# Reordering the second block of a two-block transformer kernel: four engine programs written in a new order

## The chip, the cores and the metric

One Trainium2 chip; the program runs on all 8 of its cores (two dies of four). Each core works out its own 128 tokens of the output, and carries the 128 tokens before them along where the second block needs them; no core waits for another. The metric is the device time in microseconds of the slowest core.

## The reference

Two transformer blocks on a sequence of 1024 tokens (and 16 meta tokens in the first), width 1024, all in float32. The change lies wholly in the second block:

```python
def second_block(x, mem, ...):
    h = rms_norm_2(x, pre_norm_g)
    proj = h @ w_in                                   # 1024 -> 2816
    a_u, a_v, sq, sk, sv, mq, z = split(proj)         # 512, 512, 256, 128, 128, 256, 1024
    y_a = chunked_spatial_gating(gelu(a_u), gelu(a_v), v_norm_g, v_norm_b, w_spatial, b_spatial)
    y_b = sliding_window_attention(sq, sk, sv, attn_sinks, rel_bias)     # window 128, 4 heads of 64
    mkv = rms_norm_2(mem, mem_norm_g) @ w_mem_kv      # 256 memory rows
    y_c = memory_cross_attention(mq, mk, mv)          # 4 heads of 64
    y = concat([y_a, y_b, y_c]) * silu(z)
    return x + rms_norm_2(y @ w_out, post_norm_g)
```

## The kernel before, in words

**Products in three parts.** Every float32 matrix is split in two parts, high (a cast to the format fp32r) and low (what the cast lost), and every product is three matmuls: high by high, high by low, low by high (`three`, L606). The weights come as panels of 128 x 1024 values (512 KB). A panel passes through four steps: SyncE issues its DMA into a raw place (`load`, L537); ScalarE casts it to the high part (`high`, L1037); the low part is a subtraction of 128 x 1024 values, which belongs to GpSimd (four instructions of 128 x 256, L2074) or VectorE (one instruction, L1427, `low`), by `low_by_vector`; TensorE then uses it.

**Who waits for whom.** There are eight raw places in the second block, so the load of panel p waits until the low part of panel p - 8 is done. A cast waits for its load and for its place of high and low parts: four places up to the panel `sv`, six from `av` 0 on, so it waits until TensorE is done with the panel four, or six, before it. GpSimd and VectorE take their low parts strictly in the order of the panels. The calls `prepare(p)` and `ahead(key)` in the programs of ScalarE and VectorE say where in their order the casts and the low parts up to panel p stand; each engine runs its program in order, so an instruction that waits holds up all behind it. GpSimd's program is only the loop over its low parts, with one multiply of 128 x 1024 (`x2_tok`, L2084) behind the low part of `z` 6.

**The second block.** Behind the last tile of the MLP (`dn`) come, in TensorE's order: `mv` (values of the memory rows), the column sums of squares (L922), eight transposes of the result (L929), then the panels in the order sk, sm 0-3, sv, av 0-3, au 0-3, z 0-7, wout 0 1 4 5 2 3 6 7. `sk` and `sv` are `columns` tiles (24 matmuls of 256 columns); sm, av, au, z and wout are `tokens` tiles: each panel is one chunk, six matmuls of 512 columns that add to one PSUM bank of 128 x 512. Between them stand the small ones: the transposes `sn` and `st`, the logits of the two attentions (`logits2`, 12 matmuls of 64 rows by 256 columns each), transposes of the weights p (`pt2_full`, 8 for each attention), the products with the values (`values2`, 24 matmuls of 64 columns each), the spatial product (12 matmuls of 128 columns), and the transposes of the gated result (`gated_turned`, 4 for each half).

**The other engines there.** ScalarE: casts, exponentials (L1377), Gelu (L1385, L1390), the high parts of p (L1394), a square root (L1398), Silu (L1405), the high part of yt (L1408); a change of function may need a table load. VectorE: the maxima (L1954 to L1966), the reciprocal of the sums (L1972), layer statistics and normalisation of the gating branch (L1978 to L2004), low parts of p (L1995), scaling of the two attention results (L2013), the gated products (L2018, L2023), the low part of yt (L2026), and at the end the second norm and the residual (L2032 to L2047).

**The order before** on TensorE: av 0, av 1, both logits, av 2, av 3, st, au 0-3, both sets of transposes of p, z 0-3, both `values2` at a stretch, the spatial product, z 4, z 5, gated_turned(0), z 6, z 7, wout 0 and 1, gated_turned(1), wout 4 and 5, wout 2 and 3, wout 6 and 7. The low parts are shared 15 to 15; VectorE has sm 0, sm 2, av 1, av 3, au 1, au 2, au 3, and the odd ones of z and wout.

Of the kernel before, what the change touches and what calls it, by code (L numbers as in the profile page):

```python
# [12 lines left out]
ALU = mybir.AluOpType  # L13
# [7 lines left out]
P = 128  # L21
# [93 lines left out]
TILES += [("sk", 0), ("sm", 0), ("sv", 0), ("sn", 0), ("av", 0), ("st", 0), ("au", 0), ("z", 0), ("z", 1), ("wout", 0), ("wout", 1)]  # L115
# [56 lines left out]

def low_by_vector(p):
    kind, m = PANELS[p]
    return kind == "up" or (kind, m) in (("sm", 0), ("sm", 2)) or kind in ("wo", "dn", "av", "au", "z", "wout") and m % 2 == 1 or (kind, m) == ("au", 2)
# [45 lines left out]
def build(nc, I, out, rb_scratch):  # L221
    with ExitStack() as ctx:
# [304 lines left out]
        with nc.Block() as block:  # L527
# [50 lines left out]
            def _(pe):  # L578
# [340 lines left out]
                memory_values(0)  # L919
# [12 lines left out]


                x2n = (x2n_hi, x2n_lo)
                columns(("sk", 0), x2n, 0, OWN, ready=xnlo_done)
                tokens(("sm", 0), x2n, P, BANK, 2)
# [22 lines left out]

                tokens(("av", 0), x2n, P, BANK, 2, range(0, 2))  # L960
                logits2(0)
                logits2(1)
                tokens(("av", 0), x2n, P, BANK, 2, range(2, 4))

                b = open_tile(("st", 0))
# [1230 lines left out]
```

## Time and profile before

| What | Value |
|---|---|
| Time, median of 3 runs | 705.48 us (658.17 to 705.86) |
| Profiled execution, its own time | 653.12 us |
| Its spans, 8 cores | 647.5 to 651.1 us |
| Slowest core of it | core 4, 651.1 us |
| TensorE busy on core 4 | 606.3 us (93%) |
| VectorE, ScalarE, GpSimd busy | 450.8, 388.3, 421.6 us |
| Last matmul of `dn` to the end of the span | 563 to 651.1 us |

The profiled execution's own time is 2.0 us more than the span of its slowest core, which is what lies around the span. Times of rows are microseconds from the start of the span, on core 4 unless another is named.

### The profile page before, as it was taken

The page shows a single profiled execution, that of the slowest core. Times are in us where ns is not written, and L with a number is a line of the kernel's source. Part 1 is how long each engine was busy: PE and PEld are TensorE (multiplying, and loading weights), DVE is VectorE, ACT ScalarE, POOL GpSimd, SP SyncE. Part 2 cuts the span into 40 slices and gives each one's busy share as a digit, 9 for nine tenths or more (in the row PEclk, how much of TensorE's full clock was granted, in tenths as well). Part 3 has the DMA queues.
Part 4 walks back from the last instruction along what each step waited for, and adds up shares of the span by engine and source line. Part 5 has one row for each costly group of instructions (what it writes and reads, how often), then busy time and mean ns, then how long its engine had stood idle before and what let it go on. Part 6 is the DMA issues. An engine that isn't in the chain of part 4 may idle for free.

```text
span 651.1 us, 12155 instructions; the slowest of 8 cores (647.5 to 651.1 us)
## 1 busy us (share of the span) xinstructions
PE 606.3 (93%) x4632; PEld 571.0 (88%) x4632; DVE 450.8 (69%) x828; ACT 388.3 (60%) x644; POOL 421.6 (65%) x521
## 2 busy tenths in 40 slices
PE   1989989999999999999999999999999999987895
PEld 1889989899998989888999999999999999975774
DVE  2772899999888999885487765665665344446873
ACT  3773866677897645765566653544444644467762
POOL 1445899989998958313874755745654555674684
PEclk9989999999999999999999999999999999999979
DMA  8723244455667332205354487639954455545620
GB/s 237 268 69 128 65 130 130 132 160 166 172 186 237 117 127 65 66 0 163 109 176 147 149 222 249 220 122 269 308 178 159 167 192 182 188 152 208 227 97 33
DMA packets 29009, 103.69 MB, mean 159 GB/s; under 512 B 3332, under 2 KB 3976, under 8 KB 28824
## 3 DMA queue, kind: packets, MB, share of 16 engines
q1 hardware_dynamic: 28056, 99.72, 48.9%
q10 hardware_dynamic: 896, 3.21, 1.5%
q8 instruction: 37, 0.61, 0.4%
q14 instruction: 20, 0.16, 0.1%
HBM read 102.38 MB, written 0.53 MB: 158 GB/s over the span
## 4 chain that ended last, share of the span: by engine, by line
PE 43%; DVE 10%; POOL 6%; ACT 5%; DMA 3%; issue 3%; POOLq 0%; SPq 0%; DVEq 0%; ACTq 0%
PE ps L606 41%; POOL ring_lo L2074 4%; ACT ring_hi L1037 2%; DMA raw<-in_panels 2%; DVE logit L1761 2%; DMA raw_more<-in_panels 1%; POOL more_lo L2074 1%; PE ps L798 1%; DVE pt_lo L1783 1%; DVE logit L1778 1%; ACT p L1377 0%; ACT more_hi L1037 0%; ACT tested L1229 0%; DVE prior L1732 0%; DVE vn_s L1998 0%
## 5 line engine op out<-in xcount | busy, mean ns | idle before, releaser
L2074 POOL TENSOR_TENSOR ring_lo<-raw,ring_hi 128x256 fp32r<-128x256 f32 (+1 forms) x376 | 314.9, 872 | 144.8 <-ACT ring_hi L1037 144.7
L1037 ACT CAST ring_hi<-raw 128x1024 fp32r<-128x1024 f32 (+1 forms) x127 | 131.2, 1039 | 41.9 <-PE ps L606 29.8
L606 PE MATMUL ps<-xo_hi,ring_hi 128*128 128x256 f32 (+1 forms) x344 | 99.1, 288 | 3.7 <-POOL ring_lo L2074 2.4
L606 PE MATMUL ps<-hn_hi,ring_hi 128*128 128x256 f32 x352 | 100.4, 285 | 0.7 <-POOL ring_lo L2074 0.7
L606 PE MATMUL ps<-hn_lo,ring_hi 128*128 128x256 f32 x352 | 99.6, 283 | 0.0
L606 PE MATMUL ps<-hn_hi,ring_lo 128*128 128x256 f32 x352 | 99.6, 283 | 0.0
L606 PE MATMUL ps<-xo_lo,ring_hi 128*128 128x256 f32 (+1 forms) x344 | 97.0, 282 | 0.0
L606 PE MATMUL ps<-xo_hi,ring_lo 128*128 128x256 f32 (+1 forms) x344 | 96.9, 282 | 0.0
L2074 POOL TENSOR_TENSOR ring_lo<-raw_more,ring_hi 128x256 fp32r<-128x256 f32 (+1 forms) x72 | 57.6, 832 | 43.0 <-ACT ring_hi L1037 43.0
L606 PEld LDWEIGHTS ps<-xo_hi,ring_hi 128*128 128x128 f32 x344 | 64.8, 188 | 8.6 <-issue 4.8
L606 PEld LDWEIGHTS ps<-hn_hi,ring_hi 128*128 128x128 f32 x352 | 67.5, 192 | 2.0 <-POOL ring_lo L2074 1.1
L606 PEld LDWEIGHTS ps<-hn_lo,ring_hi 128*128 128x128 f32 x352 | 67.6, 192 | 0.2 <-issue 0.2
L606 PEld LDWEIGHTS ps<-hn_hi,ring_lo 128*128 128x128 f32 x352 | 67.5, 192 | 0.0
L606 PEld LDWEIGHTS ps<-xo_lo,ring_hi 128*128 128x128 f32 x344 | 64.8, 188 | 0.2
L606 PEld LDWEIGHTS ps<-xo_hi,ring_lo 128*128 128x128 f32 x344 | 64.9, 189 | 0.0
L606 PE MATMUL ps<-a_hi,ring_hi 128*128 128x256 f32 x176 | 49.8, 283 | 0.0
L606 PE MATMUL ps<-a_lo,ring_hi 128*128 128x256 f32 x176 | 49.8, 283 | 0.0
L606 PE MATMUL ps<-a_hi,ring_lo 128*128 128x256 f32 x176 | 49.8, 283 | 0.0
L1427 DVE TENSOR_TENSOR ring_lo<-raw,ring_hi 128x1024 fp32r<-128x1024 f32 (+1 forms) x33 | 43.3, 1311 | 9.2 <-ACT ring_hi L1037 8.9
L1037 ACT CAST ring_hi<-raw_more 128x1024 fp32r<-128x1024 f32 (+1 forms) x33 | 33.3, 1021 | 19.9 <-PE ps L606 14.4
L1229 ACT ACTIVATE tested<-signed_s,cand 128x1040 f32<-128x1040 f32 x31 | 36.0, 1163 | 11.8 <-DVE cand L1689 11.3
L1676 DVE TENSOR_SCALAR_CACHE_REDUCE tested<-signed_s,cand,rank 128x912 f32<-128x912 f32 x31 | 37.9, 1221 | 1.2 <-DVE br_lo L1595 0.2
(430 smaller groups left out, 1683.4 us busy)
## 6 DMA issues: line engine op xcount, KB each, us to landing
raw<-in_panels SPq DMA_DIRECT2D x137, 512.0 KB, 4.3
raw_more<-in_panels SPq DMA_DIRECT2D x33, 512.0 KB, 4.5
x_rows<-in_x_rot ACTq DMA_DIRECT2D x4, 512.0 KB, 13.9
x_rows<-in_x_rot SPq DMA_DIRECT2D x4, 512.0 KB, 13.8
rows<-in_rows SPq DMA_DIRECT2D x1, 1538.0 KB, 10.5
raw_more<-in_panels SPq DMA_DIRECT2D x4, 384.0 KB, 3.4
raw<-in_panels SPq DMA_DIRECT2D x4, 384.0 KB, 3.5
mem_rows<-in_mem SPq DMA_DIRECT2D x2, 512.0 KB, 5.8
```

What stands on the lines that cost most here:

```text
L606: mm = pe.matmul(out_, a[x], b[y], start=first and i == 0, stop=last and i == 2)
L798: mm = pe.transpose(ps[0:k, n % 2, P * h:P * h + P], logit[:, g % 2, h, P * r:P * r + k], ident[:, :])
L1037: act.copy(w_parts(p)[0], raw_of(p)).then_inc(whi_done, 1)
L1229: act.activation(part(tested, 1), part(signed_s, 1), ACT.Sign, bias=of(cand, 1), accum_out=of(count, 1)).then_inc(lead_done, 1)
L1427: dve.tensor_tensor(lo, raw_of(p), hi, ALU.subtract).then_inc(wlo_dve, 1)
L1676: dve.tensor_scalar(part(tested, 0), part(signed_s, 0), of(cand, 0), of(rank, 0), ALU.is_lt, ALU.add, accum_out=of(count, 0)).then_inc(cou ...
L1761: o = dve.tensor_tensor_reduce(logit[:, g % 2, h, 0:main], flat(logits_bank(n), main), score[:, SC_AT[b]:SC_AT[b] + main], 1.0, SENT, ALU. ...
L1778: dve.tensor_scalar(logit[:, g % 2, h, 0:nk], logit[:, g % 2, h, 0:nk], inv_sum[:, g % 2, h:h + 1], None, ALU.mult).then_inc(prob_done, 1)
L1783: dve.tensor_tensor(pt_lo[0:k, n % 3, :], ps[0:k, n % 2, :], pt_hi[0:k, n % 3, :], ALU.subtract).then_inc(ptlo_done, 1)
L2074: o = pool.tensor_tensor(lo[:, wide * j:wide * j + wide], src[:, wide * j:wide * j + wide], hi[:, wide * j:wide * j + wide], ALU.subtract)
```

## The change

Nothing is computed differently. Four things change:

- **TensorE's order.** The st transposes move in front of av 1; the logits stand between av 0 and av 1 (first attention) and av 2 and av 3 (second); the first attention's transposes of p stand before au 3, the second's after it; each `values2` is cut into two halves of 12 matmuls, and the four halves stand behind z 0, z 1, z 2 and z 3; the spatial product stands behind z 4; gated_turned(0) behind z 6.
- **Who makes the low parts.** VectorE now has sm 1, sm 3, sv, av 1, av 2, av 3, z 0, z 1, z 3, z 4, wout 0, 1, 3, 6, 7, and GpSimd sk, sm 0, sm 2, av 0, au 0-3, z 2, z 5, z 6, z 7, wout 2, 4, 5: again 15 to 15.
- **Where the casts and low parts stand** in the programs of ScalarE and VectorE: mostly one or more panels earlier, written out panel by panel.
- **Small moves**: the high part of sv stands before the exponentials, the high and low parts of p in pairs, both scalings L2013 together; the bank order follows from `st` standing before `av` in `TILES`.

The diff, cut to its core (helpers that only wrap what stood there before are left out: `turned2`, `spatial`, `weights2`, `turned_high2`, `gate2`, `gated_high`, `turned_low2`, `values_scaled`, `gated2`, `gated_low`):

```diff
-TILES += [("sk", 0), ("sm", 0), ("sv", 0), ("sn", 0), ("av", 0), ("st", 0), ("au", 0), ("z", 0), ("z", 1), ("wout", 0), ("wout", 1)]
+TILES += [("sk", 0), ("sm", 0), ("sv", 0), ("sn", 0), ("st", 0), ("av", 0), ("au", 0), ("z", 0), ("z", 1), ("wout", 0), ("wout", 1)]
+LATE_LOW_DVE = {("sm", 1), ("sm", 3), ("sv", 0), ("av", 1), ("av", 2), ("av", 3), ("z", 0), ("z", 1), ("z", 3), ("z", 4), ("wout", 0), ("wout", 1), ("wout", 3), ("wout", 6), ("wout", 7)}
 def low_by_vector(p):
     kind, m = PANELS[p]
-    return kind == "up" or (kind, m) in (("sm", 0), ("sm", 2)) or kind in ("wo", "dn", "av", "au", "z", "wout") and m % 2 == 1 or (kind, m) == ("au", 2)
+    return kind == "up" or kind in ("wo", "dn") and m % 2 == 1 or (kind, m) in LATE_LOW_DVE
...
@@ TensorE @@
+                tokens(("av", 0), x2n, P, BANK, 2, (0,))
+                b = open_tile(("st", 0))
+                pe.wait_ge(*dve_has(("sv", 0)))
+                for t in range(2):
+                    mm = pe.transpose(ps[:, b, P * t:P * t + P], lin_f[:, 1, P * t:P * t + P], ident[:, :])
+                mm.then_inc(lin_full, 1)
+                logits2(0)
+                tokens(("av", 0), x2n, P, BANK, 2, (1, 2))
+                logits2(1)
+                tokens(("av", 0), x2n, P, BANK, 2, (3,))
+                tokens(("au", 0), x2n, P, BANK, 2, (0, 1, 2))
+                turned2(0)
+                tokens(("au", 0), x2n, P, BANK, 2, (3,))
+                turned2(1)
+                tokens(("z", 0), x2n, P, BANK, 2, (0,))
+                values2(0, (0,))
+                tokens(("z", 0), x2n, P, BANK, 2, (1,))
+                values2(0, (1,))
+                tokens(("z", 0), x2n, P, BANK, 2, (2,))
+                values2(1, (0,))
+                tokens(("z", 0), x2n, P, BANK, 2, (3,))
+                values2(1, (1,))
+                tokens(("z", 1), x2n, P, BANK, 2, (0,))
+                spatial((0, 1))
+                spatial((2, 3))
+                tokens(("z", 1), x2n, P, BANK, 2, (1, 2))
                 gated_turned(0)
+                tokens(("z", 1), x2n, P, BANK, 2, (3,))
                 pe.wait_ge(ytlo_done, 1)
...
@@ ScalarE, the order after (lines of products and activations shortened) @@
+                prepare(PANEL_AT["sm", 1])
+                act.wait_ge(stat_full, 2)
...
+                prepare(PANEL_AT["sm", 2])
+                act.wait_ge(x2_full, 1)
...
+                prepare(PANEL_AT["sm", 3])
...
+                prepare(PANEL_AT["av", 3])
...
+                prepare(PANEL_AT["au", 0])
...
+                prepare(PANEL_AT["au", 2])
...
+                prepare(PANEL_AT["z", 0])
+                weights2(0)
+                prepare(PANEL_AT["z", 2])
+                weights2(1)
+                prepare(PANEL_AT["z", 3])
...
+                turned_high2(0)
+                turned_high2(1)
...
+                prepare(PANEL_AT["z", 5])
...
+                turned_high2(2)
+                turned_high2(3)
...
+                prepare(PANEL_AT["wout", 0])
...
+                prepare(PANEL_AT["wout", 4])
+                gate2(0)
+                prepare(PANEL_AT["wout", 5])
+                gated_high(0)
+                prepare(PANEL_AT["wout", 3])
+                gate2(1)
+                prepare(PANEL_AT["wout", 6])
+                gated_high(1)
                 prepare(PANEL_AT["wout", 7])
...
@@ VectorE, the order after @@
+                prepare(PANEL_AT["sm", 1])
...
+                prepare(PANEL_AT["sm", 3])
...
+                prepare(PANEL_AT["sv", 0])
...
+                prepare(PANEL_AT["av", 2])
...
+                prepare(PANEL_AT["av", 3])
...
+                prepare(PANEL_AT["z", 3])
...
+                turned_low2(0)
+                turned_low2(1)
...
+                prepare(PANEL_AT["z", 4])
+                turned_low2(2)
+                turned_low2(3)
...
+                values_scaled(0)
+                values_scaled(1)
+                prepare(PANEL_AT["wout", 0])
...
+                gated2(0)
+                gated_low(0)
+                prepare(PANEL_AT["wout", 1])
+                gated2(1)
+                gated_low(1)
+                prepare(PANEL_AT["wout", 7])
```

## Rows read from the trace of the kernel before

**Rows 1.** The page: its first line and its first part

```profile
span 651.1 us, 12155 instructions; the slowest of 8 cores (647.5 to 651.1 us)
...
PE 606.3 (93%) x4632; PEld 571.0 (88%) x4632; DVE 450.8 (69%) x828; ACT 388.3 (60%) x644; POOL 421.6 (65%) x521
```

**Rows 2.** Core 4 by stretches: length, busy (instructions) of engines, clock, DMA

```profile
614.40:619.00 4.60, 4.60 (x43) 4.56 (x41) 3.62 (x8) 3.33 (x4) 0.66 (x1) 1.00 0.86 321
619.00:623.00 4.00, 4.00 (x21) 4.00 (x21) 1.10 (x6) 3.99 (x5) 2.78 (x5) 0.52 0.38 131
623.00:627.00 4.00, 4.00 (x13) 3.15 (x13) 3.81 (x6) 1.05 (x1) 4.00 (x4) 0.63 0.37 131
...
563.00:645.50 82.50, 69.95 (x395) 58.39 (x393) 52.29 (x75) 51.06 (x81) 55.11 (x62) 0.96 0.44 150
```

**Rows 3.** What TensorE waited for from 563 to 646 us: total, times, longest

```profile
PE ps L606 <- POOL ring_lo L2074: 5.9, 5, 1.7
PE ps L606 <- DVE ring_lo L1427: 2.0, 2, 1.9
PE ps L606 <- POOL more_lo L2074: 1.6, 2, 1.3
PE ps L606 <- DVE more_lo L1427: 1.5, 1, 1.5
PE ps L922 <- DVE acc_f L1908: 1.4, 1, 1.4
```

**Rows 4.** The chain that ended last, from 545 us on: start, length, what

```profile
569.53 5.76 PE ps L606 x48
...
594.39 1.56 ACT p L1377 x7
...
623.02 2.33 POOL x_tok L2084
625.34 4.22 POOL ring_lo L2074 x4
629.57 5.19 POOL more_lo L2074 x4
...
639.63 5.77 PE ps L606 x24
```

**Rows 5.** Stretches of core 4 early in the kernel

```profile
39.00:41.00 2.00, 0.06 (x2) 0.01 (x1) 1.67 (x3) 1.91 (x4) 1.12 (x2) 1.00 0.02 4
...
43.00:45.00 2.00, 2.00 (x11) 2.00 (x11) 1.21 (x3) 0.82 (x3) 2.00 (x4) 0.50 0.74 262
```

**Rows 6.** GpSimd in order of time: start, busy, instruction, count, [idle before]

```profile
571.38 2.83 POOL L2074 TENSOR_TENSOR ring_lo<-raw,ring_hi 128x256 fp32r<-128x256 f32 x4 [4.28 <-ACT ring_hi L1037]
...
589.72 2.82 POOL L2074 TENSOR_TENSOR ring_lo<-raw,ring_hi 128x256 fp32r<-128x256 f32 x4
603.98 7.55 POOL L2074 TENSOR_TENSOR ring_lo<-raw_more,ring_hi 128x256 fp32r<-128x256 f32 x8 [11.43 <-ACT ring_hi L1037]
...
634.72 7.54 POOL L2074 TENSOR_TENSOR ring_lo<-raw,ring_hi 128x256 fp32r<-128x256 f32 x8
```

**Rows 7.** VectorE in order of time

```profile
576.56 1.22 DVE L1427 TENSOR_TENSOR ring_lo<-raw,ring_hi 128x1024 fp32r<-128x1024 f32 x1
...
591.10 1.23 DVE L1954 SCALAR_TENSOR_TENSOR ps<-ps,bias 128x1024 f32<-128x1024 f32 x1 [2.90 <-PE ps L606]
...
610.81 2.50 DVE L1998 TENSOR_SCALAR vn_s<-av_s,bag,small 128x128 f32<-128x128 f32 x4
...
632.42 1.76 DVE L1427 TENSOR_TENSOR more_lo<-raw,more_hi 128x1024 fp32r<-128x1024 f32 x1
```

**Rows 8.** ScalarE in order of time

```profile
609.28 1.28 ACT L1398 ACT_TABLE_LOAD   x1
...
620.04 2.94 ACT L1037 CAST ring_hi<-raw_more 128x1024 fp32r<-128x1024 f32 x3
```

**Rows 9.** DMA issues from 540 to 640 us: count, size, median us to landing

```profile
raw<-in_panels SPq DMA_DIRECT2D x16, 512.0 KB, 4.5
```

More of the change, by code:

```diff
@@ new lines, in spatial, with gated_turned @@
+                def spatial(gs):
+                    pe.wait_ge(vnlo_done, 1)
+                    pe.wait_ge(wsplo_done, 1)
+                    pe.wait_ge(p2lo_done, 4)
+                    for g in gs:
+                        mm = three(ps[:, 5, P * g:P * g + P], [a[:, g, :] for a in (wt_hi, wt_lo)], [a[:, P * g:P * g + P] for a in (vn_hi, vn_lo)], True, True)
+                    if gs[-1] == 3:
+                        mm.then_inc(sp_full, 1)
+                def gated_turned(h):
+                    pe.wait_ge(yz_done, h + 1)
+                    for c in range(4):
+                        mm = pe.transpose(ps[:, 5 - h, P * c:P * c + P], y_tok[:, BANK * h + P * c:BANK * h + P * c + P], ident[:, :])
+                    mm.then_inc(yt_full, 1)
@@ L994, in _ @@
-                values2(0)
-                values2(1)
-                pe.wait_ge(vnlo_done, 1)
-                pe.wait_ge(wsplo_done, 1)
-                pe.wait_ge(p2lo_done, 4)
-                for g in range(4):
-                    mm = three(ps[:, 5, P * g:P * g + P], [a[:, g, :] for a in (wt_hi, wt_lo)], [a[:, P * g:P * g + P] for a in (vn_hi, vn_lo)], True, True)
-                mm.then_inc(sp_full, 1)
-                def gated_turned(h):
-                    pe.wait_ge(yz_done, h + 1)
-                    for c in range(4):
-                        mm = pe.transpose(ps[:, 5 - h, P * c:P * c + P], y_tok[:, BANK * h + P * c:BANK * h + P * c + P], ident[:, :])
-                    mm.then_inc(yt_full, 1)
@@ L1022, in _ @@
+                tokens(("wout", 1), yt, 0, BANK, 2, (2, 3))
             @block.scalar
@@ new lines, in _ @@
+                act.activation(root_f[:, OWN + 1:OWN + 2], ps[:, 4, OWN + 1:OWN + 2], ACT.Sqrt, bias=eps[:, 0:1]).then_inc(frt_done, 1)
+                prepare(PANEL_AT["sm", 2])
+                act.wait_ge(x2_full, 1)
+                act.wait_ge(scale_done, 1)
+                for h in range(2):
+                    act.activation(x2_tok[:, BANK * h:BANK * h + BANK], ps[:, 6 + h, :], ACT.Copy, scale=scale_f[:, OWN + 1:OWN + 2]).then_inc(x2_copied, 1)
+                prepare(PANEL_AT["sm", 3])
@@ new lines, in _ @@
+                for r in range(2):
+                    b = tile(("mv", r))
+                    act.copy(mv_hi[:, r, :], ps[:, b, 0:MEM]).then_inc(act_read, 1)
+                prepare(PANEL_AT["av", 3])
+                b = tile(("sm", 0))
+                act.activation(qm_tok[:, :], ps[:, b, :], ACT.Copy, scale=scale_f[:, OWN:OWN + 1]).then_inc(act_read, 1)
+                prepare(PANEL_AT["au", 0])
+                act.wait_ge(*dve_has(("sk", 0)))
+                act.copy(sk_hi[:, :], lin_f[:, 0, :]).then_inc(linhi_done, 1)
@@ L1930, in row_of @@
                     return rows[:, a:a + n]
-                for r in range(2):
-                    less_high(("mv", r), mv_lo[:, r, :], mv_hi[:, r, :], ps[:, bank_of(("mv", r)), 0:MEM])
-                dve.wait_ge(scale_done, 1)
                 def scaled(n, key):
@@ new lines, in _ @@
+                lg = [ps[:, 4 + 2 * kind:6 + 2 * kind, :].rearrange("p u (m k) -> p (u m) k", m=2) for kind in range(2)]
+                sinks = row_of("attn_sinks_2")
+                prepare(PANEL_AT["sm", 1])
+                dve.wait_ge(frt_done, 3)
+                dve.reciprocal(scale_f[:, 0:OWN + 2], root_f[:, 0:OWN + 2]).then_inc(scale_done, 1)
+                prepare(PANEL_AT["sm", 3])
+                for r in range(2):
+                    less_high(("mv", r), mv_lo[:, r, :], mv_hi[:, r, :], ps[:, bank_of(("mv", r)), 0:MEM])
```

196 lines of the change are left out of this document (73 added, 123 removed).

## The prediction, made before the kernel was built

> **What bounds the kernel now.** I read the page first: TensorE is busy 93% of a span of 651.1 us [rows 1], so only stretches where it stands still or runs at a low clock can give time back. Then I read the stretches of the slowest core. Up to 563 us the change touches nothing. From 563 us to TensorE's last matmul at 645.4 us TensorE is busy 69.95 of 82.5 us [rows 2], so it stands still for 12.5 us. The list of waits says on what [rows 3]: 1.4 us on the column sums (`acc_f`), which the change leaves alone, and 11.0 us on low parts of weight panels, 7.5 us of it on GpSimd and 3.5 us on VectorE. Second, the granted clock: it is 1.00 up to 619 us, then 0.52 for 4 us and 0.63 for 4 us [rows 2]. These are 4 x 0.48 + 4 x 0.37 = 3.4 us of work lost at the lower of the two levels, 1.2 GHz. TensorE was busy through the whole stretch before that fall (4.60 of 4.60 us, 43 instructions), with the products of 64 columns. Last the chain of waits: from 623 us on it lies on GpSimd, low part after low part, until TensorE starts its last 24 matmuls at 639.63 us [rows 4]. So the end of the kernel hangs on GpSimd's queue, not on TensorE.
>
> What a perfect order could reach: 11.0 us of waits and 3.4 us of clock, 14.4 us. TensorE's last matmul would end at 645.4 - 14.4 = 631.0 us. I call this the floor. 5.7 us of tail (the second norm, the output) follow in either case, as nothing in it is changed.
>
> **The change part by part.** No instruction is added or taken away; what moves is order, and who makes which low part.
>
> *Prices.* A chunk (six matmuls of 512 columns) takes 5.77 / 4 = 1.44 us, a `columns` tile 5.76 / 2 = 2.88 us [rows 4]. A GpSimd low part takes 2.83 us with VectorE quiet [rows 6], and 5.19 us when VectorE makes two low parts and a product meanwhile [rows 4]. One of VectorE's takes 1.22 us alone and 1.76 beside GpSimd [rows 7]. Two GpSimd panels took 7.54 us while two VectorE low parts ran [rows 6]: 7.54 - 2 x 2.83 = 1.9, so each VectorE low part puts 0.95 us on GpSimd's queue; I count 1.0. Where VectorE read PSUM for one operand (591.10 [rows 7]), the GpSimd low part at 589.72 us kept its 2.82 us [rows 6]; so only VectorE operations with both operands in SBUF cost GpSimd time. The Trainium skill, SBUF — State Buffer, section Who interferes with whom, states that: "A DVE instruction with two SBUF inputs contends with a GpSimd instruction that reads SBUF", and that the second to start fully blocks. The trace agrees on who disturbs whom; by full blocking a low part would add its whole 1.22 us instead of 0.95, and the sum below would come out some 3 us later.
>
> *sm and sv.* sm 0 and sm 1 are cast before ScalarE waits for the column sums, where it stood idle; behind them are queued only the three square roots, which need the sums anyway. The 48 matmuls of the second half of `mv` and of `sk` run from 569.53 us for 5.76 us [rows 4]. The cast of sm 2 now stands before the copies to `x2_tok` and waits until `mv` is through (572.4 us), that of sm 3 until `sk` is (575.3 us): the copies to `x2_tok`, `mv_hi` and then `qm_tok` queue behind, and none is needed before 582 us. sm 0 and sm 1 have their low parts before 572 us, sm 2 (572.4 + 1.0 + 2.8) at 576.2 and sm 3 (575.3 + 1.0 + 1.2) at 577.5, each before its turn, so TensorE runs through: 575.3 + 4 x 1.44 + 2.9 = 584.0 us for the end of sv. Then sn, av 0, st, logits, av 1, av 2, logits, av 3 (the small ones 0.5, 1.0 and 0.8 us) end at 592.1 us; TensorE stood for 3.5 us on VectorE in this part before.
>
> *GpSimd, first half.* The cast of sv waits for sm 0's place, until 575.3 + 1.4 = 576.8 us, and that of av 0 follows, so GpSimd can start av 0 at 578.9 us. Six low parts then stand in a row (av 0, au 0 to 3, z 2). Beside them VectorE makes six (av 1 to 3, z 0, z 1, z 3). au 3 is ready at 578.9 + 5 x 2.83 + 5 x 1.0 = 598.1 us, z 2 at 601.9. TensorE has au 0 to 2 and the transposes behind it at 597.4, so it waits 0.7 us for au 3 and is done with it at 599.6 us.
>
> *ScalarE, the exponentials and casts.* After z 0 (590.5 us) it never stands: table load 1.28 [rows 8], four exponentials 1.9 (seven of their eight instructions 1.56, [rows 4]), casts of z 1 and z 2, four exponentials 1.8, z 3, two high parts of p with the small exponential 1.3, table and Gelu 1.9, z 4 and z 5. Casts take 2.94 / 3 = 0.98 us [rows 8]. Together 13.1 us: the cast of z 5 ends at 603.6 us. Loads do not hold it: they land 4.5 us after their issue [rows 9], and that of z 4, for one, is issued when au 0's low part is done, 588 us, for a cast at 602.
>
> *Small products between chunks.* TensorE goes z 0, half, z 1, half, and so on. The first half needs the low parts of p at 601.9 us, and TensorE gets there at 602.0. The halves end at 611.5 us. I price the clock's fall at nothing in this part: the 64-column products no longer stand together, each 1.3 us of them is followed by 1.4 us of full chunks. The normalised `vn` takes VectorE 2.5 us [rows 7] and two more passes of 1.1 us from 607.1 on; with the low part it is ready at 613.5, so the spatial product waits 0.7 us. gated_turned(0) waits 1.8 us more, since VectorE has the scaling, wout 0's low part and two products in front of it. These waits cost nothing at the end, as what follows is later.
>
> *GpSimd, second half: the path that sets the end.* z 5 starts at 603.6 us. Up to wout 2 stand six low parts (z 5, 6, 7, wout 4, 5, 2) and the multiply of `x2_tok` (2.3 us, [rows 4]): 6 x 2.83 + 2.4 = 19.4 us. VectorE meanwhile makes z 4, wout 0, 1, 3 and 6 (5 x 1.0) and five passes of 512 elements from SBUF at 0.5 (2.7): 27.1 us, and 0.3 for hand-overs. wout 2 is ready at 631.0 us. TensorE has done wout 5 at 627.7 and stands 3.3 us. Then four chunks: 631.0 + 5.8 = 636.8 us against 645.4. Before, the same four chunks (24 matmuls) started at 639.63 us, behind the same low part [rows 4]. That is a gain of 8.6 us.
>
> **The sum.** 653.12 us (the profiled execution, 2.0 us around its span of 651.1) less 8.6 is 644.5 us. The median of the three runs shown, 705.48 us, lies 52 us above the profiled execution; no row shows where these would go, and the change does not touch them. The lowest run, 658.17, lies 5 us above it, and I let the range reach for that. Bounds of the unknown cost, GpSimd beside VectorE: at 2.83 us each without a loss, wout 2 is ready at 623, TensorE's own work decides, and it ends at the floor: 653.12 - 14.4 = 638.7 us. At the other end see the second rival.
>
> **The rivals.**
>
> *TensorE decides.* If VectorE's passes mostly fall beside the places where GpSimd stands anyway, wout 2 comes before 626.5 us and the gain is 13 us or more: 638.7 to 640. For it: GpSimd stood for 11.4 us at 604 us before [rows 6], slack is there. Against it: two panels took 7.54 and 7.55 us [rows 6] whenever VectorE was at work.
>
> *GpSimd becomes the bound and the kernel is slower.* The place: twelve low parts in a nearly unbroken row from 578.9 us to wout 2. In my sum one takes (631.0 - 578.9 - 2.4 - 1.8) / 12 = 4.0 us. If it is more than (639.6 - 578.9 - 4.2) / 12 = 4.7 us, wout 2 comes so late that the last matmul is past 645.4. At the 5.2 us of [rows 4] the row ends at 645.5 us, TensorE at 651.3, and the time is 659.0 us. For it: VectorE now has its low parts next to GpSimd's nearly everywhere. Against it: 5.2 was one panel among several of 2.8 to 4.2.
>
> *The clock falls by idleness.* Early in the kernel TensorE stood nearly 2 us (busy 0.06 of 2.00) and was then granted 0.50 while busy all the time [rows 5]. In my forecast it stands 3.3 us before wout 2. A fall there would make the last chunks run at 1.2 GHz; a loss like that of [rows 2] costs 1.7 to 3.4 us: 646.2 to 647.9. The Trainium skill, TensorE: Matmul & The Clock Gate, section What's actually happening, has the clock set by how busy the engine was, with the low level after idleness; by that rule alone the fall at 619 us, after 4.6 us without a pause, would have had its cause in the waits before it, and this rival is the likelier.
>
> *The change doesn't do what it says.* Casts and low parts stand further ahead, but an in-order engine that waits early holds up what follows (sm 2 and sm 3 on ScalarE, z 3 on VectorE, which waits some 2.5 us for its cast). If the waits only move and the low clock stays too, the time is 650 to 655 us.
>
> **How the numbers follow.** Forecast as reckoned, 641 to 647 us: 0.47. Clock falls by idleness, or GpSimd takes 4.2 us rather than 4.0, 646 to 650: 0.19. TensorE decides, below 640: 0.17. Waits only move, 650 to 655: 0.12. Slower, 656 and more: 0.05. 2% of 653.12 us is 13.1 us, about what a measurement of this kernel can tell from no change. Only the case in which TensorE decides passes it. So faster 0.17, same 0.47 + 0.19 + 0.12 = 0.78, slower 0.05. The range goes from the floor, 638, to 656, which takes in the moved waits and the 5 us by which the lowest run lies above the profile.
>
> **What would show it right or wrong.** Right: the waits of TensorE from 563 us on fall from 12.5 to about 9 us, nearly all on GpSimd, with one over 2 us directly before wout 2, and none on av 1 or av 3; sv's products end near 584; no clock below 1.00 between 600 and 625 us; GpSimd's low parts last some 4 us from 579 on; the last matmul ends near 637. Wrong: a wait on ScalarE's casts in the chain (places or loads come free too late), a low clock among the halves of the values' products, or low parts of p that come more than 1 us after TensorE.

## The result, and the profile after

| What | Before | After |
|---|---|---|
| Time, median of 5 runs each | 658.17 us (653.35 to 705.86) | 647.44 us (646.48 to 689.53) |
| Ratio, after to before | | 0.987, 95% interval 0.984 to 0.990 |
| The profiled execution, its own time | 653.12 us | 647.44 us |
| Its spans, 8 cores | 647.5 to 651.1 us | 639.2 to 645.3 us |
| The tail, median of the 8 cores | 82.15 us | 74.7 us |

The change makes the kernel faster by 1.3%. The forecast was 644.5 us (638 to 656) and "same" within 2%. The ratio leaves out executions in which one die ran at a lower clock.

Because the untouched first part ends anywhere between 559 and 572 us, depending on core and execution, I measure the second block by itself: the **tail** runs from VectorE's last addition of `dn` to the start of ScalarE's last square of the output (`o_junk`). It was 82.05 to 82.21 us on the eight cores before, and 74.7 to 74.8 after, but for one core with 73.1. The forecast gain was 8.6 us; by the tail it is 7.4. Core 4 began the tail 1.4 us later in the profile of after (last addition at 564.79 us, before at 563.37), so 1.4 us is to be added to every forecast moment. The changed kernel has three lines more, so L606 is now L609 and L2074 is L2111.

First the page of the changed kernel. TensorE's busy time is what it was (606.2 us against 606.3 [rows 1]), in a span 5.8 us shorter. So the time was won from standing still and from the clock, not from work.

```profile
span 645.3 us, 12158 instructions; the slowest of 8 cores (639.2 to 645.3 us)
...
PE 606.2 (94%) x4632; PEld 570.5 (88%) x4632; DVE 455.1 (71%) x828; ACT 388.3 (60%) x644; POOL 428.4 (66%) x521
```

Then core 4 of the changed kernel by stretches, with the columns of [rows 2]. The low clock at 619 to 627 us is gone: 1.00 from 600 to 632 us, all the small products among them. A new fall stands at 632 us, just behind the stretch in which TensorE did nothing.

```profile
600.00:625.00 25.00, 23.09 (x133) 18.76 (x133) 22.01 (x42) 20.06 (x27) 22.87 (x23) 1.00 0.58 190
...
630.00:632.00 2.00, 0.00 (x0) 0.00 (x0) 2.00 (x2) 0.09 (x1) 2.00 (x2) 1.00 0.00 0
632.00:636.00 4.00, 3.83 (x10) 3.05 (x11) 1.11 (x1) 0.00 (x0) 0.02 (x1) 0.57 0.00 0
```

The list of TensorE's waits of the changed kernel, core 4, 563 to 646 us, answers to [rows 3]. 12.4 us have become 6.9. The two largest groups of before (5.9 us on `ring_lo` of GpSimd in five pieces, 3.5 us on VectorE's low parts of panels) have shrunk to one piece of 2.4 us directly before `wout` 2.

```profile
PE ps L609 <- POOL ring_lo L2111: 2.4, 1, 2.4
PE ps L980 <- DVE acc_f L1937: 1.4, 1, 1.4
PE ps L609 <- POOL more_lo L2111: 1.2, 2, 0.9
PE ps L609 <- DVE vn_lo L2050: 0.7, 1, 0.7
PE ps L609 <- DVE p_lo L1964: 0.6, 1, 0.6
PE ps L972 <- DVE y_tok L1978: 0.6, 1, 0.6
```

The chain that ended last, same core (the answer to [rows 4]). From 609.53 us on it is GpSimd's queue without a gap, as before, until the last 24 matmuls. Those take 7.32 us where they took 5.77: here the new fall of the clock is paid.

```profile
609.53 3.33 POOL ring_lo L2111 x4
612.86 2.79 POOL x_tok L2121
615.65 4.20 POOL ring_lo L2111 x4
619.85 3.93 POOL more_lo L2111 x5
...
627.29 4.74 POOL ring_lo L2111 x4
632.03 0.14 issue
632.17 7.32 PE ps L609 x24
```

GpSimd in order of time, same core (columns as in [rows 6]). The row of twelve low parts begins with `av` 0 at 580.38 us and ends with `wout` 2. One lasts 2.81 us where VectorE does nothing that disturbs, and up to 5.20 where it does. The long gap of 11.43 us [rows 6] is gone.

```profile
580.38 5.20 POOL L2111 TENSOR_TENSOR more_lo<-raw_more,more_hi 128x256 fp32r<-128x256 f32 x4 [2.50 <-ACT more_hi L1052]
585.54 6.77 POOL L2111 TENSOR_TENSOR ring_lo<-raw,ring_hi 128x256 fp32r<-128x256 f32 x8
592.28 2.81 POOL L2111 TENSOR_TENSOR more_lo<-raw,more_hi 128x256 fp32r<-128x256 f32 x4
...
599.79 3.80 POOL L2111 TENSOR_TENSOR ring_lo<-raw_more,ring_hi 128x256 fp32r<-128x256 f32 x4
605.52 3.81 POOL L2111 TENSOR_TENSOR more_lo<-raw,more_hi 128x256 fp32r<-128x256 f32 x4 [1.92 <-ACT more_hi L1052]
...
627.26 4.77 POOL L2111 TENSOR_TENSOR ring_lo<-raw,ring_hi 128x256 fp32r<-128x256 f32 x4
```

VectorE in order of time, same core, four of its rows. GpSimd is busy beside all of them, and the price of that neighbourhood runs both ways: two operations of 128 x 4 last 0.59 and 0.67 us, and the low part of `vn` (128 x 512) takes 2.12 us, where it took 0.69 in the kernel before with GpSimd idle. The row of `z` 3 also shows the wait for its cast, 1.96 us.

```profile
591.06 0.59 DVE L2009 TENSOR_TENSOR small<-small,rows 128x4 f32<-128x4 f32 x1
591.68 0.67 DVE L2011 TENSOR_SCALAR small<-small 128x4 f32<-128x4 f32 x1
...
600.52 1.78 DVE L1456 TENSOR_TENSOR ring_lo<-raw,ring_hi 128x1024 fp32r<-128x1024 f32 x1 [1.96 <-ACT ring_hi L1052]
...
614.09 2.12 DVE L2050 TENSOR_TENSOR vn_lo<-vn_s,vn_hi 128x512 fp32r<-128x512 f32 x1 [0.69 <-ACT vn_hi L1429]
```

### The profile page after: what moved, and what is told of

It reads as the page before. It is cut to its first block, busy times and chain, and to the rows that moved or that the text cites. A ratio compares the mean times of both kernels' runs of the same rounds, so it can differ in the third digit from the quotient of the medians.

```text
span 645.3 us, 12158 instructions; the slowest of 8 cores (639.2 to 645.3 us)
## 1 busy us (share of the span) xinstructions
PE 606.2 (94%) x4632; PEld 570.5 (88%) x4632; DVE 455.1 (71%) x828; ACT 388.3 (60%) x644; POOL 428.4 (66%) x521
## 4 chain that ended last, share of the span: by engine, by line
PE 38%; DVE 11%; POOL 6%; ACT 6%; DMA 4%; issue 3%; SPq 1%; POOLq 0%; DVEq 0%; ACTq 0%
PE ps L609 36%; POOL ring_lo L2111 4%; DMA raw<-in_panels 3%; ACT ring_hi L1052 2%; DVE logit L1790 2%; POOL more_lo L2111 2%; DMA raw_more<-in_panels 1%; PE ps L801 1%; DVE pt_lo L1812 1%; ACT tested L1244 1%; DVE logit L1807 1%; DVE prior L1761 1%; ACT p L1368 0%; ACT more_hi L1052 0%; DVE score L1767 0%
## 5 line engine op out<-in xcount | busy, mean ns | idle before, releaser
L2111 POOL TENSOR_TENSOR ring_lo<-raw,ring_hi 128x256 fp32r<-128x256 f32 (+1 forms) x376 | 317.3, 878 | 136.3 <-ACT ring_hi L1052 136.2
L609 PE MATMUL ps<-xo_hi,ring_hi 128*128 128x256 f32 (+1 forms) x344 | 99.7, 290 | 3.7 <-POOL ring_lo L2111 2.4
L609 PE MATMUL ps<-hn_hi,ring_hi 128*128 128x256 f32 x352 | 100.5, 286 | 0.6 <-POOL ring_lo L2111 0.3
L609 PE MATMUL ps<-hn_lo,ring_hi 128*128 128x256 f32 x352 | 99.6, 283 | 0.0
L609 PE MATMUL ps<-hn_hi,ring_lo 128*128 128x256 f32 x352 | 99.6, 283 | 0.0
L609 PE MATMUL ps<-xo_lo,ring_hi 128*128 128x256 f32 (+1 forms) x344 | 97.5, 284 | 0.0
L609 PE MATMUL ps<-xo_hi,ring_lo 128*128 128x256 f32 (+1 forms) x344 | 97.3, 283 | 0.0
L609 PEld LDWEIGHTS ps<-xo_hi,ring_hi 128*128 128x128 f32 x344 | 65.3, 190 | 8.6 <-issue 4.8
L609 PEld LDWEIGHTS ps<-hn_hi,ring_hi 128*128 128x128 f32 x352 | 67.5, 192 | 2.2 <-issue 0.8
L2111 POOL TENSOR_TENSOR ring_lo<-raw_more,ring_hi 128x256 fp32r<-128x256 f32 (+1 forms) x60 | 48.2, 835 | 31.8 <-ACT ring_hi L1052 31.8
L609 PEld LDWEIGHTS ps<-hn_lo,ring_hi 128*128 128x128 f32 x352 | 67.5, 192 | 0.2 <-issue 0.2
L609 PEld LDWEIGHTS ps<-hn_hi,ring_lo 128*128 128x128 f32 x352 | 67.5, 192 | 0.0
L609 PEld LDWEIGHTS ps<-xo_lo,ring_hi 128*128 128x128 f32 x344 | 65.3, 190 | 0.2
L609 PEld LDWEIGHTS ps<-xo_hi,ring_lo 128*128 128x128 f32 x344 | 65.4, 190 | 0.0
L609 PE MATMUL ps<-a_hi,ring_hi 128*128 128x256 f32 x176 | 49.8, 283 | 0.0
L609 PE MATMUL ps<-a_lo,ring_hi 128*128 128x256 f32 x176 | 49.8, 283 | 0.0
L609 PE MATMUL ps<-a_hi,ring_lo 128*128 128x256 f32 x176 | 49.8, 283 | 0.0
L1582 DVE SCALAR_TENSOR_TENSOR score<-relu_s,w_tok,score 128x456 f32<-128x456 f32 (+2 forms) x40 | 34.9, 872 | 5.7 <-ACT relu_s L1173 2.3
```

Of the source, the lines that this page charges most:

```text
L609: mm = pe.matmul(out_, a[x], b[y], start=first and i == 0, stop=last and i == 2)
L1582: dve.scalar_tensor_tensor(out=score[:, a:a + w], in0=relu_s[:, r, 0:w], scalar=w_tok[:, blk, h:h + 1], in1=score[:, a:a + w], op0=ALU.mul ...
L2111: o = pool.tensor_tensor(lo[:, wide * j:wide * j + wide], src[:, wide * j:wide * j + wide], hi[:, wide * j:wide * j + wide], ALU.subtract)
```

## The experiments

My theory: GpSimd's queue sets the end; whatever adds or takes away time there moves the tail by as much; and the clock falls in the last wait. Rivals: TensorE's or VectorE's own work decides, or the gain lies in the small products and their clock. Eleven kernels were run. Every ratio is to the kernel before, on the same chip. "Tail" is the median of eight cores.

| Run | Based on | Tail, us | Ratio, 95% interval |
|---|---|---|---|
| multiply last | after | 70.4 | 0.976 (0.967 to 0.984) |
| values at a stretch | after | 72.7 | 0.982 (0.973 to 0.990) |
| wait filled | after | 73.1 | 0.983 (0.972 to 0.994) |
| GpSimd does more | after | 77.6 | 0.992 (0.988 to 0.997) |
| two operands more | after | 76.7 | 0.993 (0.990 to 0.996) |
| one operand more | after | 76.2 | 0.989 (0.984 to 0.994) |
| order alone | after | 76.1 (74.4 to 83.6) | 0.997 (0.993 to 1.002) |
| order alone, multiply last | after | 76.7 (73.7 to 83.6) | 0.990 (0.984 to 0.995) |
| share alone | before | 82.7 (81.1 to 85.3) | 1.004 (1.000 to 1.007) |
| multiply last | before | 80.25 | 0.997 (0.994 to 1.000) |
| values in halves | before | 83.15 | 1.000 (0.997 to 1.003) |

A tail is that of the profiled execution. It separates the versions more sharply than the time does, since the time carries the spread of the first part. The medians of the times behind the ratios are 646.8 us for the changed kernel, 643.1 for the multiply last, 647.3 for the values at a stretch and 647.5 for the wait filled. Of these three only the first is faster than the changed kernel by its time as well. The gains of the other two stand in the tail alone, as the intervals of their ratios take in the 0.987 of the changed kernel.

### The multiply of x2_tok behind the last low part (on the changed kernel)

```diff
-                    if PANELS[p] == ("z", 6):
+                    if PANELS[p] == ("wout", 2):
                         pool.wait_ge(x2_copied, 2)
```

> The multiply of x2_tok on GpSimd stands behind the low part of wout 2 instead of behind z 6; nothing else differs from the changed kernel. Theory (GpSimd's queue up to wout 2 sets the end, and the clock falls in the wait before it): wout 2 is ready 2.4 to 2.8 us sooner, TensorE's wait of 2.4 us before it is under 0.3 us, the clock stays at 1.00, the last 24 matmuls take 5.8 us instead of 7.3, and the time is 3.5 to 4 us below the changed kernel (ratio to the kernel before about 0.981). Rival (the gain came from TensorE's order and the clock, GpSimd's lateness is incidental): within 0.5 us of the changed kernel.

The tail falls by 4.3 us, more than the 2.8 us that the multiply had taken in the row. The chain of waits of this kernel, core 4, shows both shares:

```profile
621.80 3.77 POOL ring_lo L2111 x4
625.57 0.14 issue
625.71 5.99 PE ps L609 x24
```

`wout` 2's low part lasts 3.77 us where it lasted 4.74, since it now lies beside one low part of VectorE's instead of two. Counted from the start of the tail on the same core, it is ready 3.2 us earlier (625.71 - 561.57 = 64.1 us against 632.17 - 564.79 = 67.4). And with a wait of 0.7 us before them in place of 2.4, the last 24 matmuls keep the full clock: 5.99 us where they took 7.32. The wait is longer than the 0.3 us expected, and `wout` 2 is ready earlier than the 2.4 to 2.8 us expected; the time is 3.7 us below the changed kernel's (643.1 against 646.8), inside the expected 3.5 to 4. GpSimd's queue is confirmed as the path that sets the end. This is the fastest version: its ratio to the kernel before is 0.976 (0.967 to 0.984), where the change alone has 0.987 (0.984 to 0.990).

### The last wait filled with products nobody reads (on the changed kernel)

```diff
                 pe.wait_ge(ytlo_done, 2)
+                for _ in range(9):
+                    pe.matmul(ps[:, 7, :], yt_hi[:, 0, :], w_parts(PANEL_AT["wout", 5])[0][:, 0:BANK], start=True, stop=True)
                 tokens(("wout", 0), yt, 0, BANK, 2, (2, 3))
```

> Before wout 2, TensorE runs nine matmuls of 512 columns whose result nobody reads (about 2 us, in a wait of 2.4 us); the output is unaffected. Theory (the clock falls because TensorE stands still there): the clock stays at 1.00 in the last chunks, these take 5.8 us instead of 7.3, and the time is about 1.5 us below the changed kernel. Rival (the fall has another cause, or comes with the end of the kernel): the same fall, time the same or up to 2 us above.

The clock is 1.00 through the last chunks. In this kernel's chain, core 4, the last 24 matmuls are back at the price of [rows 4]:

```profile
623.11 4.77 POOL ring_lo L2113 x4
627.88 0.04 issue
627.92 5.79 PE ps L609 x24
```

The low part in front of them is as long as in the changed kernel (4.77 us), and the tail is 1.6 us shorter. So the fall of the clock behind a wait of 2.4 us costs 1.55 us in the last chunks. The changed kernel says so once more by itself: on core 2, where the fall came only after the last matmul, the tail is 73.1 us with the same wait of 2.41 us. So the wait brought the fall in time to cost something on seven cores of eight. The expected 1.5 us show in the tail only: the median time is 647.5 us, against 646.8 for the changed kernel.

### One more multiply on GpSimd (on the changed kernel)

```diff
                         pool.tensor_tensor(x2_tok[:, :], x2_tok[:, :], rows[:, a:a + n], ALU.mult).then_inc(x2_done, 1)
+                        pool.tensor_tensor(btoe.rearrange("p h k -> p (h k)"), rows[:, a:a + n], rows[:, a:a + n], ALU.mult)
```

> GpSimd has a second multiply of 128 x 1024 (into a place nobody reads) behind that of x2_tok. Theory (GpSimd's queue sets the end): wout 2 is ready 2.4 to 2.8 us later, the wait before it grows to about 5 us, and the time is 2.4 to 3 us above the changed kernel. Rival (incidental): under 1 us above.

The tail is 2.85 us longer. The added instruction takes 2.30 us in this kernel's chain (core 4), and the end of it reads:

```profile
625.08 5.70 POOL ring_lo L2111 x4
630.77 0.14 issue
630.91 8.21 PE ps L609 x24
```

The same low part of `wout` 2 now takes 5.70 us: it lies beside three VectorE low parts instead of two. The last matmuls start 70.2 us behind the start of the tail (630.91 - 560.75), 2.8 us later than in the changed kernel: GpSimd's queue passes the addition on in full, and something for the new neighbour. The wait is 4.1 us, and on this core the clock behind it stays low for longer, so that the 24 matmuls take 8.21 us (on five cores they take 7.3).

### Both products with the values at a stretch (on the changed kernel)

```diff
-                values2(0, (0,))
                 tokens(("z", 0), x2n, P, BANK, 2, (1,))
-                values2(0, (1,))
                 tokens(("z", 0), x2n, P, BANK, 2, (2,))
-                values2(1, (0,))
                 tokens(("z", 0), x2n, P, BANK, 2, (3,))
-                values2(1, (1,))
+                values2(0)
+                values2(1)
```

> The four halves of the values' products stand at a stretch behind z 3, as before; the rest is the changed kernel. Theory (GpSimd's queue sets the end): the clock falls to 0.50 behind the 48 products of 64 columns and costs TensorE some 3 us between 610 and 622 us, the wait of 2.4 us before wout 2 takes it up, and the time is within 1 us of the changed kernel. Rival (the gain was the clock): 3 us or more above the changed kernel.

The fall of the clock that the halves avoid is back on all eight cores, yet the tail is shorter by 2.0 us. The theory had it within 1 us of the changed kernel: the time is (647.3 against 646.8 us), the tail is not. Core 0 of this kernel by stretches:

```profile
606.00:610.00 4.00, 4.00 (x38) 4.00 (x37) 3.97 (x8) 3.38 (x5) 3.79 (x6) 1.00 0.90 256
612.00:620.00 8.00, 8.00 (x25) 6.60 (x26) 6.87 (x15) 4.19 (x6) 8.00 (x8) 0.50 0.29 98
```

TensorE was busy for 4.00 of 4.00 us with 64-column products and was then granted 0.50 for ten microseconds while busy all the time. This slows TensorE, and through it VectorE, so that VectorE's low part of `wout` 1 falls elsewhere. GpSimd's low parts of `wout` 5 and 2 get shorter: 2.81 and 3.96 us on core 4, against 4.25 and 4.77 in the changed kernel. On five cores, 4 among them, no wait is left before `wout` 2 and no second fall follows; the chain there lies on TensorE. Two cores wait 0.7 us. Core 3 still waits 2.4 us, and its tail is the changed kernel's, 74.7 us. A slower TensorE in the middle did not lengthen the tail, so it was not the bound there. It also shows how far the phase between two queues decides, which the theory had left out.

### The new order with the old share of low parts

```diff
-LATE_LOW_DVE = {("sm", 1), ("sm", 3), ("sv", 0), ("av", 1), ...}
-    return kind == "up" or kind in ("wo", "dn") and m % 2 == 1 or (kind, m) in LATE_LOW_DVE
+    return kind == "up" or (kind, m) in (("sm", 0), ("sm", 2)) or kind in ("wo", "dn", "av", "au", "z", "wout") and m % 2 == 1 or (kind, m) == ("au", 2)
```

> The changed kernel with the old share of low parts: only the order of the programs is new. Theory: the casts come early, GpSimd has wout 0, 4, 2 behind z 6 and wout 2 is ready sooner than in the changed kernel, but VectorE carries au 1 to 3 and the odd z: 75 to 78 us, most of the gain of 7.4 us comes from the order. Rival (order and share only work together): 80 us or more.

The order brings 6.05 us of the median tail's 7.4, but the time of the whole kernel does not move beyond its interval (ratio 0.997, 0.993 to 1.002). TensorE's waits on core 5 say what the share was for:

```profile
PE ps L606 <- POOL ring_lo L2108: 2.1, 1, 2.1
PE ps L606 <- DVE more_lo L1453: 1.7, 1, 1.7
PE ps L977 <- DVE acc_f L1934: 1.4, 1, 1.4
PE ps L606 <- DVE p_lo L1961: 0.9, 1, 0.9
```

The 2.1 us are for `sv`, which GpSimd has in the old share, and the 1.7 us for `wout` 5, which VectorE has. That the whole kernel gains so little has another cause. On core 5 the clock is at 0.50 from 603 to 626 us, and its tail is 83.6 us; two cores without a fall there have 74.4. The time is that of the slowest core.

### Old share, and the multiply last

The edit is the one above, with the multiply behind `wout` 6, GpSimd's last low part in this share.

> The new order with the old share of low parts (as in the run of the order alone, tail 76.1 us) and GpSimd's multiply of x2_tok behind its last low part. Output unchanged. If the new share of low parts is worth something for itself: tail 73 to 75, against 70.4 with the new share, because wout 5 is VectorE's in this share and it comes late (1.7 us of wait there) however free GpSimd is. Rival (the new share matters only as long as the multiply stands in GpSimd's row): tail 70 to 71.

The wait for `wout` 5 is 1.7 us on every core, as the first theory said (1.4 to 1.7 with the multiply in the row), and the rival's 70 to 71 us came on no core. But the tail (76.7 us, 73.7 to 83.6) lies above the theory's range on six cores. The clock falls on seven; on core 3, where it does not, the tail is 73.7 us, inside the range. With the multiply last the new share thus makes more of a difference than with it in the row: 70.4 against 76.7 us, and 3.3 us even against core 3. Core 4 of this kernel by stretches:

```profile
604.00:606.00 2.00, 1.12 (x6) 0.62 (x4) 1.97 (x5) 1.99 (x3) 1.17 (x2) 1.00 0.96 371
608.00:630.00 22.00, 22.00 (x77) 19.38 (x76) 11.27 (x24) 9.88 (x12) 11.00 (x14) 0.50 0.37 142
```

TensorE is busy for 22.00 of 22.00 us and stays at the low level throughout.

### The new share with the old order

The edit is the new `low_by_vector` and `LATE_LOW_DVE` in the kernel before, and nothing else.

> The kernel before with the new share of low parts alone (GpSimd gets au 0 to 3, z 5, z 7, wout 5; VectorE sm 1, sm 3, sv, av 2, z 0, z 4, wout 0, wout 6); no program is reordered. The measure is the stretch from the last addition of dn to the second o_junk, 82.1 us before, 74.7 us in the changed kernel. Theory (the path is the casts, then GpSimd's queue up to wout 2): with the casts as late as before, GpSimd has z 7, wout 4, 5, 2 behind z 6 and is 0 to 2 us later than before: 82 to 84 us. Rival (the share alone brings the gain): 75 to 78 us.

82.7 us, as before within 1 us: alone the share does nothing, or harm. The eight cores split in two: four at 81.1 to 81.3, four at 84.1 to 85.3. The chain of core 3 shows how:

```profile
634.72 5.71 POOL ring_lo L2077 x4
640.43 0.14 issue
640.56 7.97 PE ps L609 x24
```

Same pattern: `wout` 2 at 5.71 us beside three low parts of VectorE, a wait of 4.0 us, a fall of the clock. On core 4 the same low part takes 3.77 us, the wait is 0.7, and the 24 matmuls 5.72.

### The kernel before, with the multiply last

```diff
-                    if PANELS[p] == ("z", 6):
+                    if PANELS[p] == ("wout", 6):
```

> The kernel before with the multiply of x2_tok behind GpSimd's last low part (wout 6). Theory (GpSimd's queue set the end before as well): wout 2 is ready some 2.4 us sooner, the stretch is 79.5 to 80.5 us instead of 82.1. Rival (before, TensorE and its clock set the end): 81.5 to 82.5 us.

80.25 us, 1.9 less than before (the multiply had 2.3 us in the chain [rows 4]), inside the range of the theory. GpSimd's queue set the end in the kernel before too. Not all of the 2.3 us came through: in this kernel's chain (core 7) the low part at 636.15 us waits for its cast, and the cast for TensorE.

### The kernel before, with the values in halves

```diff
-                tokens(("z", 0), x2n, P, BANK, 2)
-                values2(0)
-                values2(1)
+                for j in range(4):
+                    tokens(("z", 0), x2n, P, BANK, 2, (j,))
+                    values2(j // 2, j % 2)
```

Left out of the cut: `values2` takes the half as its second argument.

> The kernel before with the values' products in halves between the chunks of z 0 to z 3, and nothing else. Theory (GpSimd's queue set the end): the clock stays at 1.00 from 610 to 628 us, which returns 3.4 us to TensorE and is lost again waiting for GpSimd: 81 to 82 us. Rival (the clock is what the change won): 78 to 79 us.

The tail is 83.15 us, 1.0 more than before, and above the 81 to 82 us expected; the rival (78 to 79) is further off. Core 4 of this kernel by stretches:

```profile
611.00:630.00 19.00, 17.96 (x110) 15.78 (x111) 15.88 (x28) 13.51 (x17) 13.56 (x14) 1.00 0.57 182
632.00:636.00 4.00, 0.69 (x3) 0.63 (x4) 1.90 (x2) 1.34 (x2) 4.00 (x5) 1.00 0.01 3
636.00:639.00 3.00, 3.00 (x9) 2.33 (x8) 0.00 (x0) 0.00 (x0) 3.00 (x5) 0.50 0.03 5
```

The halves take the fall behind the small products away here too: 1.00 for 19 us. The time so won is spent in front of GpSimd: TensorE stands 4.6 us before `wout` 0, a low part of GpSimd's in this share, and falls to 0.50 behind it. The 3.4 us of clock that I counted as a gain to be had [rows 2] were worth nothing by themselves.

### VectorE beside GpSimd: one more operation, with two operands and with one

```diff
                 gated2(0)
+                dve.tensor_tensor(spare, rows[:, a_:a_ + n_], rows[:, a_:a_ + n_], ALU.mult)
                 gated_low(0)
```

(in the kernel a small function `extra` holds this line; `spare` is a place of 128 x 1024 that nobody reads any more) and, in the second kernel, in its place two instructions with one operand each:

```diff
+                for i in range(2):
+                    dve.tensor_scalar(spare[:, BANK * i:BANK * i + BANK], rows[:, a_ + BANK * i:a_ + BANK * i + BANK], 2.0, None, ALU.mult)
```

> The changed kernel with one more VectorE instruction: a product of two operands in SBUF, 128x1024, into a place nobody reads any more, standing ahead of the low part of yt of the first half, where VectorE was idle for 1.4 us. The output is unchanged. Theory (a VectorE operation with both operands in SBUF puts about its own length on GpSimd's queue): the GpSimd low parts around it are longer by 0.9 to 1.2 us in all, wout 2 comes that much later, and the time from the last addition of dn to the last square of the output (74.7 us in the changed kernel) grows to 75.6 to 75.9. Rival (the longer GpSimd low parts have another cause, or its queue absorbs this one in a phase that merely shifts): less than 0.4 us more.

> The same place, but two VectorE instructions of 128x512 with one operand in SBUF and a constant in place of the product. The output is unchanged. Theory (only two SBUF operands cost GpSimd time): the GpSimd low parts keep their lengths, the tail stays 74.6 to 75.0 us. Rival (any VectorE work on SBUF slows GpSimd): the tail grows by 0.5 us or more.

The tail grew by 2.0 us with two operands and by 1.5 us with one (74.7 to 76.7 and 76.2). Both numbers are larger than the theory said, and the second meets the rival's condition. GpSimd and VectorE in order of time take them apart. The two low parts `wout` 4 and `wout` 2, first in the changed kernel (core 6):

```profile
619.12 3.28 POOL L2111 TENSOR_TENSOR more_lo<-raw_more,more_hi 128x256 fp32r<-128x256 f32 x4
...
626.57 4.76 POOL L2111 TENSOR_TENSOR ring_lo<-raw,ring_hi 128x256 fp32r<-128x256 f32 x4
```

with the product of two operands (core 6):

```profile
617.31 5.30 POOL L2116 TENSOR_TENSOR more_lo<-raw_more,more_hi 128x256 fp32r<-128x256 f32 x4
...
625.82 5.72 POOL L2116 TENSOR_TENSOR ring_lo<-raw,ring_hi 128x256 fp32r<-128x256 f32 x4
```

and with one operand (core 6):

```profile
615.54 3.64 POOL L2117 TENSOR_TENSOR more_lo<-raw_more,more_hi 128x256 fp32r<-128x256 f32 x4
...
623.40 5.74 POOL L2117 TENSOR_TENSOR ring_lo<-raw,ring_hi 128x256 fp32r<-128x256 f32 x4
```

With two operands `wout` 4 is 2.02 us longer, because VectorE's low part of `wout` 1 now falls beside it as well, and `wout` 5 between the two is 0.98 shorter for the same reason (3.28 against 4.26). The difference, 1.04 us, is the price of the operation itself, inside the 0.9 to 1.2 expected. With one operand `wout` 4 is 0.36 longer and `wout` 5 0.05: 0.4 us for two instructions, less than half, but not nothing. In both kernels `wout` 2 is then 0.96 to 0.98 us longer, since it ends late enough to meet a third low part of VectorE's. That last microsecond is the same in both and is an effect of being late, whatever the cause.

The Trainium skill, SBUF — State Buffer, section Who interferes with whom, lets `tensor_scalar` contend with GpSimd when it runs in a mode that uses two ports. The 0.4 us agree with some contention; no run here shows in which mode it ran. VectorE's own side says that such an instruction can be held up by GpSimd: the `tensor_scalar` of 128 x 4, with one operand in SBUF and a constant, took 0.67 us beside a busy GpSimd (L2011 above) and 0.17 beside an idle one (L1960, last fence).

## Why the prediction was right, and where it was not

**What bounds the kernel: right.** "The end of the kernel hangs on GpSimd's queue, not on TensorE" held before the change and after it. Taking 2.8 us from the row gave 4.3, adding 2.3 cost 2.85, and taking 2.3 from the row of before gave 1.9.

**GpSimd, the row that sets the end: right, within 0.5 us.** `z` 5 started at 605.5 us; with the shift of 1.4 it was forecast for 605.0. Twelve low parts took 47.0 us (580.38 us on, the sum of their rows), 3.9 each, where the sum had 4.0. `wout` 2 was ready at 632.2 us, forecast 631.0 + 1.4 = 632.4. The single prices hold one by one: a low part beside nothing 2.8, beside one low part of VectorE's 3.8, beside two 4.8, beside three 5.7. A product of 128 x 512 with both operands in SBUF costs about half of that: 3.28 with one such, 4.25 with one and a low part. So a VectorE low part costs 0.95 us, not its whole 1.22. The prediction says that with the whole 1.22 its sum would come out some 3 us later; that takes all eleven of VectorE's low parts. In the sum as it stands only the five behind `z` 5 count, as the start of `z` 5 is set by its cast, so it would have come out 5 x 0.22 = 1.1 us later. Two small misses offset each other: `z` 5 started 0.5 us late, and from there to the last matmuls it took 26.65 us, where the sum had 27.4. The rival with GpSimd at 4.7 us and more did not come.

**The last wait: right in place, 2.4 us instead of 3.3**, as TensorE reached it 0.7 us later than reckoned, and the low part came 0.2 earlier.

**The last four chunks: wrong.** The step "Then four chunks: 631.0 + 5.8 = 636.8 us" took the full clock for granted. The term of 5.77 us measured 7.32. This is the rival "the clock falls by idleness", which I had priced at 1.7 to 3.4 us and given the smaller chance; it came at 1.55, on top of the forecast mechanism. The measured 647.44 us lies in this rival's span (646 to 650), just outside the one given to the forecast as reckoned (641 to 647). With that and the 0.2 us by which `wout` 2 came early the books close: 8.6 - 1.55 + 0.2 = 7.25 us of gain, and the tail says 7.3 on core 4 (82.03 before, 74.70 after, each up to the last matmul) and 7.4 in the median. The forecast of 644.5 us was too low by this term and by 1.4 us for the later start on the slowest core: 644.5 + 1.3 + 1.4 = 647.2, measured 647.44. The 1.4 us are chance, no part of the change: the tail begins between 559.7 and 564.8 us on the cores of either kernel.

**The small products between chunks: the price of nothing held, what it was worth did not.** No clock below 1.00 from 580 us to the wait before `wout` 2, on any of the eight cores, and in the kernel before the halves take the fall away too. But the fall there cost the kernel nothing, as GpSimd decided; so the 3.4 us of clock in my floor were not to be had by this edit alone. And the cover is thin: with the old share of low parts most cores fell in just these halves. Their wait before the first half is 0.9 us, against 0.6 here. But it is 0.9 on all eight cores, and two cores of the one kernel and one of the other did not fall, so this wait alone does not decide; what does stays open.

**Smaller terms.** The wait for `au` 3 was 0.9 us (forecast 0.7), the low parts of p 0.6 (nothing), `vn` 0.7 (0.7), gated_turned(0) 0.55 (1.8). None reached the end of the kernel, as forecast. All waits of TensorE came to 6.9 us, where the prediction had about 9. VectorE was slower than its prices because, its low parts apart, I had counted only what it does to GpSimd, not the reverse: a 128 x 4 operation lasts 0.6 to 0.8 us here, where it took 0.16 before. Its idle time absorbed it.

**The share of low parts:** I priced it only through its place in GpSimd's row. The runs show it to be worth 1.4 us of the median tail on top of the order, 6.3 us once the multiply is last (part of it clock), and nothing, or a loss, without the order. The order without it gains 6.05 us of tail, but leaves 3.8 us of waits at `sv` and `wout` 5 and in the slowest cores a long low clock. Order and share belong together: 1.3% together, and apart nothing that is clear of the noise (ratios 0.997, 0.993 to 1.002, and 1.004, 1.000 to 1.007).

**"The change doesn't do what it says", "TensorE decides":** neither came. In every kernel with the new order and share TensorE's last wait is for GpSimd, but for five cores of the one with the values at a stretch.

## What to carry to other kernels

Find the queue that sets the end and ask first what stands in it that nobody is waiting for: one multiply moved behind four more low parts gave 4.3 us of tail, more than half of what four rewritten engine programs gave. When a gain leaves the fastest engine waiting, count its clock behind the wait as a term of the sum, not as a rival. And price two engines that read the same memory per pair of operations that overlap, then check which pairs still overlap when the row is shifted by a microsecond.

## What the runs showed of the hardware

- **TensorE's clock falls in two ways.** After standing still: 2.4 us of idleness, then 0.57 for the next 4 us (on one core of eight the fall came later). And without standing still: busy for 4.00 of 4.00 us with 64-column products, then 0.50 for 10 us with TensorE always busy. The Trainium skill, TensorE: Matmul & The Clock Gate, section What's actually happening, sets the clock by how busy the engine was; this second fall does not agree with that, as the engine was busy for all of the 4.00 us ahead of it, and its only wait between 590 us and the fall was one of 0.9 us.
- **It can stay low for very long.** With 512-column chunks, the 64-column halves and the spatial product in turn, TensorE stayed at 0.50 for 22 us, busy for all of them. It began about 2 us behind a wait of 0.9 us. In the kernel before with the values in halves a mixture of the same parts ran at 1.00 for 19 us. What decides between the two is open.
- **GpSimd's price for a neighbour comes in steps** of 0.95 us for each VectorE subtraction of 128 x 1024 with both operands in SBUF: 2.8, 3.8, 4.8, 5.7 us for the same four instructions.
- **Tiny VectorE operations suffer most in proportion**, with one operand in SBUF too, though not all of them (a reciprocal of 128 x 4 beside GpSimd took 0.18 us). The two of 128 x 4 that took 0.59 and 0.67 us above took 0.16 and 0.17 us in the kernel before, core 4, in order of time, where GpSimd stood idle:

```profile
593.62 0.16 DVE L1958 TENSOR_TENSOR small<-small,rows 128x4 f32<-128x4 f32 x1
593.82 0.17 DVE L1960 TENSOR_SCALAR small<-small 128x4 f32<-128x4 f32 x1
```
